# Query factors after their differences, staggered state-space work, and gates beside the last group

### Which function is being tuned?

```python
log_a = jax.nn.log_sigmoid((gate_lr @ w_gate_up + b_gate).astype(F32)) / GLA_GATE_NORM
gc = jnp.cumsum(to_chunks(log_a, GLA_HEADS), axis=3)
...
diff = jnp.where(causal[:, :, None], g_[:, :, :, None, :] - g_[:, :, None, :, :], -jnp.inf)
scores = jnp.einsum('bhik,bhijk->bhij', q_, jnp.exp(diff) * k_[:, :, None, :, :])
```

```python
y_b = mamba2_branch(z, xbc, dt_raw, conv_w[i], conv_b[i], dt_bias[i], a_log[i],
                    d_skip[i], ssm_norm_g[i])
gates = jax.nn.sigmoid(gate_logits + b_gates[i])
gate_a, gate_b = jnp.split(gates, 2, axis=-1)
merged = gate_a * (y_a @ w_proj_a[i]) + gate_b * (y_b @ w_proj_b[i])
x = x + merged @ w_out[i]
```

### Which lines change?

In linear attention the query factor of a level (`query`) is issued one slot after its difference (`front`), and ScalarE copies the filler's products out one product later (`act_late`). In the state-space inputs, the copies, taps and silus of a tile come one or two products after it. In a head, the segment differences come before the copy of the decays, and the multiplication by CB (`weights`) comes after the states. The second branch's first six gate products become the last group's filler, the other two come behind that group's norm sums, and all eight gates get tiles of their own (`GATE3`); the high and low halves of the branch's 16 tiles, now kept from tile 54 on, are made partly earlier.

```diff
--- before.py
+++ after.py
@@ -274,6 +274,7 @@
         self.GD = list(range(20, 28)) + list(range(36, 40)) + list(range(16, 20))
         self.Y = [32, 33, 34, 35, 56, 69, 57, 58]
         self.GATE = [24, 25, 26, 27, 67, 68, 70, 71]
+        self.GATE3 = [48, 49, 50, 51, 52, 53, 70, 71]
         self.gcols = m.small[:, 224:288].rearrange("p (q b h) -> p q b h", q=4, h=HEADS)
         self.gcol_bg = m.small[:, 288:304].rearrange("p (b h) -> p b h", h=HEADS)
 
@@ -937,16 +938,17 @@
                           U, um)
         last_norm = iter(())
         for g in range(MG):
-            following = self.pe_ssd_inputs(e, g + 1, U, um) if g + 1 < MG else iter(())
+            following = self.pe_ssd_inputs(e, g + 1, U, um) if g + 1 < MG else self.pe_late_gates(e, range(6), U, um)
             pump(self.pe_ssd_group(e, g, last_norm), following, 1.1)
             drain(following)
             last_norm = self.pe_group_norm(e, g)
-        drain(last_norm)
+        next(last_norm)
+        drain(self.pe_late_gates(e, range(6, KD), U, um))
         for f in range(KD):
-            self.pe_gated(e, f, 1, "w_proj_b_3", lambda k: (r(48 + k), r(32 + k)), lambda k: VE.at("yb3_low", k),
-                          range(2 * KD), U, um)
+            drain(self.pe_product(e, "lin", ("p3", 1, f), "w_proj_b_3", f, lambda k: (r(54 + k), r(32 + k)),
+                                  lambda k: VE.at("yb3_low", k), range(2 * KD)))
         after = self.pe_residual_sums(e, "out3", "var", None, True)
-        for f, _ in enumerate(self.pe_linear(e, "out3", "w_out_3", range(8), lambda k: (r(64 + k), r(24 + k)),
+        for f, _ in enumerate(self.pe_linear(e, "out3", "w_out_3", range(8), lambda k: (r(self.GATE3[k]), r(24 + k)),
                                              lambda k: VE.at("merged_low", k))):
             after(f)
         drain(self.pe_feed_forward(e, "mlp", [("up", "w_mlp_up_3", 0)], 32, "w_mlp_down_3",
@@ -996,6 +998,12 @@
     def pe_ssd_inputs(self, e, g, U, um):
         for j, (f, _, _) in enumerate(self.ssd_tiles(g)):
             yield from self.pe_product(e, "lin", ("ssd", g, j), "w_in_3", f, U, um)
+            yield
+
+    def pe_late_gates(self, e, fs, U, um):
+
+        for f in fs:
+            yield from self.pe_product(e, "lin", ("g3", 1, f), "w_in_3", 72 + f, U, um)
             yield
 
     def pe_gated(self, e, f, branch, proj, src, ready, kts, U, um):
@@ -1111,6 +1119,16 @@
             AC.after(e).activation(dst(f), self.bank(st, f), func, scale=scale).then_inc(
                 AC.sem, AC.mark(st, f, frees=(st, f)))
             yield
+
+    def act_late(self, e, products):
+
+        for i, (st, f, _, _) in enumerate(products):
+            self.act_highs(e, st, f)
+            yield
+            if i:
+                self.act_copy_out(e, products[i - 1][0:2], *products[i - 1][2:4])
+            yield
+        self.act_copy_out(e, products[-1][0:2], *products[-1][2:4])
 
     def act_token_major(self, e, st, dst):
         AC = self.AC
@@ -1335,9 +1353,9 @@
         drain(self.act_token_major(e, "gv", lambda b: t(36 + b)))
 
         def att_inputs():
-            yield from self.act_linear(e, "gr2", range(12, 16), lambda f: t(28 + f), ACT.Silu, fine=True)
-            yield from self.act_linear(e, "aq", range(16, 20), lambda f: t(41 + f), ACT.Copy, fine=True)
-            yield from self.act_linear(e, "ak", range(20, 24), lambda f: t(41 + f), ACT.Copy, fine=True)
+            yield from self.act_late(e, [("gr2", f, t(28 + f), ACT.Silu) for f in range(12, 16)] +
+                                     [("aq", f, t(41 + f), ACT.Copy) for f in range(16, 20)] +
+                                     [("ak", f, t(41 + f), ACT.Copy) for f in range(20, 24)])
             yield from self.act_token_major(e, "av", lambda b: t(65 + b))
         fill = att_inputs()
         pump(self.act_gla(e), fill, 1.0)
@@ -1624,19 +1642,27 @@
             self.act_gated(e, f, 0, VE.at("gated", 0, f - 1) if f else VE.at("ya3_low", KD - 1))
         last_norm = iter(())
         for g in range(MG):
-            following = self.act_ssd_inputs(e, g + 1) if g + 1 < MG else iter(())
+            following = self.act_ssd_inputs(e, g + 1) if g + 1 < MG else self.act_late_gates(e, range(6))
             pump(self.act_ssd_group(e, g, last_norm), following, 1.1)
             drain(following)
             last_norm = self.act_group_norm(e, g)
-        drain(last_norm)
-        for k in range(2 * KD):
-            e.wait_ge(*VE.at("yb3", k))
+        def high(k):
+            e.wait_ge(*VE.at("yb3" if k >= 2 * KD - 2 else "ssd_gated", 2 * KD - 1))
             e.wait_ge(*PE.at("ssd_y", MH - 1))
-            AC.after(e).activation(r(48 + k), t(32 + k), ACT.Copy).then_inc(AC.sem, AC.mark("yb3_high", k))
+            AC.after(e).activation(r(54 + k), t(32 + k), ACT.Copy).then_inc(AC.sem, AC.mark("yb3_high", k))
+        next(last_norm)
+        for k in range(6):
+            high(k)
+        next(last_norm)
+        for k in range(6, 10):
+            high(k)
+        drain(self.act_late_gates(e, range(6, KD)))
+        for k in range(10, 2 * KD):
+            high(k)
         for f in range(KD):
-            self.act_gated(e, f, 1, VE.at("gated", 1, f - 1) if f else VE.at("yb3_low", 0))
+            self.act_highs(e, "p3", 1, f)
             e.wait_ge(*VE.at("merged", f))
-            AC.after(e).activation(r(64 + f), t(24 + f), ACT.Copy).then_inc(AC.sem, AC.mark("merged_high", f))
+            AC.after(e).activation(r(self.GATE3[f]), t(24 + f), ACT.Copy).then_inc(AC.sem, AC.mark("merged_high", f))
         for f in range(KD):
             self.act_highs(e, "out3", f)
             self.act_square(e, "out3", "var", f, t(f), VE.at("out3", "res", f))
@@ -1670,10 +1696,12 @@
@@ -1685,11 +1713,39 @@
                     e.wait_ge(*VE.at("ssd_conv", g, j - 2))
                 elif g:
                     e.wait_ge(*VE.at("ssd_conv", g - 1, j + 2))
-                AC.after(e).activation(self.S[ch % 2], self.bank("ssd", g, j), ACT.Copy).then_inc(
+                AC.after(e).activation(self.S[j % 2], self.bank("ssd", g, j), ACT.Copy).then_inc(
                     AC.sem, AC.mark("ssd_raw", g, j, frees=("ssd", g, j)))
-                e.wait_ge(*VE.at("ssd_conv", g, j))
-                AC.after(e).activation(dst, dst, ACT.Silu).then_inc(AC.sem, AC.mark("ssd_in", g, j))
-            yield
+        for j in range(6):
+            self.act_highs(e, "ssd", g, j)
+            yield
+            if j:
+                out(j - 1)
+            if 0 <= j - 2 < 4:
+                dst = tiles[j - 2][1]
+                e.wait_ge(*VE.at("ssd_conv", g, j - 2))
+                AC.after(e).activation(dst, dst, ACT.Silu).then_inc(AC.sem, AC.mark("ssd_in", g, j - 2))
+            yield
+        out(5)
+
+    def act_late_gates(self, e, fs):
+        PE, AC, VE = self.PE, self.AC, self.VE
+
+        def out(f):
+            e.wait_ge(*PE.at("g3", 1, f))
+            if f < 6:
+                e.wait_ge(*VE.at("ssd_done", MG - 2))
+            else:
+                e.wait_ge(*PE.at("ssd_y", MH - 1))
+            AC.after(e).activation(self.t(self.GATE3[f]), self.bank("g3", 1, f), ACT.Sigmoid,
+                                   bias=self.v("b_gates_3", 8 + f)).then_inc(
+                AC.sem, AC.mark("g3", 1, f, frees=("g3", 1, f)))
+        for f in fs:
+            self.act_highs(e, "g3", 1, f)
+            yield
+            if f > fs[0]:
+                out(f - 1)
+            yield
+        out(fs[-1])
 
     def act_gated(self, e, f, branch, ready):
         AC = self.AC
@@ -2235,6 +2291,9 @@
                 e.wait_ge(*PE.at("gla_level", h - 2, li + 4))
             VE.after(e).tensor_tensor(x.rearrange("p (b s) -> p b s", s=2 * s), g3, ref, ALU.subtract).then_inc(
                 VE.sem, VE.mark("gla_diff", h, li))
+
+        def query(h, li):
+            x = E[h % 2][li % 2]
             e.wait_ge(*AC.at("gla_e", h, li))
             if li == 0:
                 e.wait_ge(*AC.at("gq", h))
@@ -2254,6 +2313,7 @@
             VE.after(e).tensor_tensor(wide(SCORES[h]), wide(self.bank("gla_diag", h)), self.masked("ident"),
                                       ALU.mult).then_inc(VE.sem, VE.mark(frees=("gla_diag", h)))
             for li in range(len(LEVELS)):
+                query(h, li)
                 if li + 1 < len(LEVELS):
                     front(h, li + 1)
                 yield
@@ -2454,20 +2514,29 @@
             self.dve_gated(e, f, 0, t(24 + f))
         last_norm = iter(())
         for g in range(MG):
-            following = self.dve_ssd_inputs(e, g + 1) if g + 1 < MG else iter(())
+            following = self.dve_ssd_inputs(e, g + 1) if g + 1 < MG else self.dve_late_gates(e, range(6))
             pump(self.dve_ssd_group(e, g, last_norm), following, 1.1)
             VE.here("ssd_done", g)
             drain(following)
             last_norm = self.dve_group_norm(e, g)
+        def low(k):
```

(52 more changed lines are left out.)

### Where does the old version spend its time?

One profiled execution on the slowest core, in us unless ns is written; L12 is line 12 of the kernel. 1 busy time (PEld: TensorE's weight loads), 2 busy tenths in 40 slices (PEclk: granted clock), 3 DMA queues, 4 the chain that ended last, 5 costly groups with the idle time before them and its releaser, 6 DMA issues.

```text
span 4048.8 us, 40053 instructions
## 1 busy us (share of the span) xinstructions
PE 3635.1 (90%) x15628; PEld 2807.3 (69%) x15628; DVE 2113.8 (52%) x2792; ACT 1450.6 (36%) x1806; POOL 293.2 (7%) x152
## 2 busy tenths in 40 slices
PE   7999688888999886799999899979998888898998
PEld 5887566576888565566776588856776665686886
DVE  7555699754333436566432433344457777534443
ACT  2322326433222444366222232234334554323222
POOL 3000000000000143222222000000000000000000
PEclk9999899899999887799999999989999998998999
DMA  7563122222332110111111232322221111222322
GB/s 291 182 195 122 52 65 71 78 73 69 98 99 90 52 63 32 37 63 45 47 55 50 76 99 95 97 65 68 79 78 51 48 52 42 68 93 68 96 97 73
DMA packets 94109, 331.52 MB, mean 82 GB/s; under 512 B 10448, under 2 KB 11600, under 8 KB 93664
## 3 DMA queue, kind: packets, MB, share of 16 engines
q1 hardware_dynamic: 92336, 325.68, 24.6%
q10 hardware_dynamic: 1584, 3.28, 0.2%
HBM read 326.82 MB, written 2.10 MB: 81 GB/s over the span
## 4 chain that ended last, share of the span: by engine, by line
PE 68%; DVE 22%; ACT 8%; issue 1%; DMA 0%; POOL 0%; DVEq 0%; SPq 0%; ACTq 0%; POOLq 0%
PE bank L372 17%; PE bank L373 16%; PE bank L374 16%; DVE work L1961 7%; PE bank L417 3%; PE bank L441 2%; PE bank L442 2%; DVE weight_ring_low L1767 2%; PE bank L443 2%; PE bank L376 2%; PE bank L820 2%; DVE scratch L1865 2%; DVE work L2568 1%; ACT weight_ring_high L1100 1%; ACT L1713 1%
## 5 line engine op out<-in xcount | busy, mean ns | idle before, releaser
L372 PE MATMUL bank<-work_split,weight_ring_high 128*128 128x512 f32 x3664 | 1496.5, 408 | 107.1 <-DVE weight_ring_low L1767 92.3
L373 PE MATMUL bank<-work_split,weight_ring_high 128*128 128x512 f32 x3664 | 1446.3, 395 | 0.0
L374 PE MATMUL bank<-work_split,weight_ring_low 128*128 128x512 f32 x3664 | 1444.6, 394 | 0.0
L372 PEld LDWEIGHTS bank<-work_split,weight_ring_high 128*128 128x128 f32 x3664 | 700.6, 191 | 325.8 <-issue 95.1
L1767 DVE TENSOR_TENSOR weight_ring_low<-weight_ring,weight_ring_high 128x1024 fp32r<-128x1024 f32 (+1 forms) x452 | 547.5, 1211 | 562.0 <-ACT weight_ring_high L1100 549.6
L373 PEld LDWEIGHTS bank<-work_split,weight_ring_high 128*128 128x128 f32 x3664 | 701.7, 192 | 151.8 <-issue 14.2
L374 PEld LDWEIGHTS bank<-work_split,weight_ring_low 128*128 128x128 f32 x3664 | 699.5, 191 | 150.8
L1100 ACT ACTIVATE weight_ring_high<-weight_ring 128x1024 fp32r<-128x1024 f32 (+1 forms) x528 | 554.7, 1051 | 685.5 <-PE bank L374 475.0
L1767 POOL TENSOR_TENSOR weight_ring_low<-weight_ring,weight_ring_high 128x1024 fp32r<-128x1024 f32 x76 | 189.5, 2493 | 853.4 <-ACT weight_ring_high L1100 445.0
L441 PE MATMUL bank<-work_split,weight_ring_high 128*128 128x512 f32 x448 | 182.3, 407 | 64.0 <-DVE work_split L1854 44.4
L1961 DVE SCALAR_TENSOR_TENSOR work<-work,vector_columns 128x511 f32<-128x511 f32 (+7 forms) x258 | 192.2, 745 | 9.1
(11 more groups left out here) (347 smaller groups left out, 3288.8 us busy)
## 6 DMA issues: line engine op xcount, KB each, us to landing
weight_ring<-weights SPq DMA_DIRECT2D x504, 512.0 KB, 3.3
work<-ada_w_T SPq DMA_DIRECT2D x72, 512.0 KB, 4.3
weight_ring<-weights SPq DMA_DIRECT2D x24, 384.0 KB, 3.0
weight_ring<-weights SPq DMA_DIRECT2D x24, 256.0 KB, 2.6
work<-x SPq DMA_DIRECT2D x4, 512.0 KB, 11.5
work<-rel_rows ACTq DMA_DIRECT2D x8, 256.0 KB, 3.1
out<-work SPq DMA_DIRECT2D x1, 2048.0 KB, 6.2
constant_columns<-constants SPq DMA_DIRECT2D x1, 1408.0 KB, 9.1
```

Of the source, the lines that this page charges most:

```text
L372: e.matmul(bank, pair(w[0], at), x, start=first, stop=False)
L373: e.matmul(bank, pair(w[0], at), x_low, start=False, stop=False)
L374: last = e.matmul(bank, pair(w[1], at), x, start=False, stop=end)
```

### What were the times without the change?

| | before |
|---|---|
| median of 3 runs (lowest to highest) | 4047.24 us (4044.26 to 4048.85) |
| profiled execution: time, span | 4050.57 us, 4048.8 us |
| mean granted TensorE clock | 0.947 |
| PE, PEld busy | 3635.1 us (90%), 2807.3 us (69%) |
| DVE, ACT, POOL busy | 2113.8 us (52%), 1450.6 us (36%), 293.2 us (7%) |
| chain that ended last | PE 68%, DVE 22%, ACT 8% |

### Did it help?

| | before | after |
|---|---|---|
| median | 4047.15 us (4044.26 to 4048.85, 4 runs) | 3927.12 us (3926.67 to 3929.36, 4 runs) |
| span of the profiled execution | 4048.8 us | 3925.1 us |
| mean granted clock | 0.947 | 0.959 |

A forecast was written before the change was run, and what follows sets the result against it. The prediction took TensorE, starved by waits, to set the pace where the change acts. It summed 27 us (last group and gates), 22 us (middle groups) and 8 us (linear attention) to 57 us, giving 3990 us, range 3955 to 4022 us.

The forecast's parts named there:

- 27 us for the last group and its gates: Last state-space group and eight gates: six gates as filler turn 95 us into 68 us, saving about 27 us.
- 22 us for the seven middle groups: Middle state-space groups: about half of the other 43 us of TensorE's waits for VectorE comes back, 22 us.
- 8 us for linear attention: Linear attention: differences issued ahead shorten the loop of waits for exponentials and key factors, counted as 8 us.
- TensorE sets the pace: Where the change acts: TensorE is the bound but starved; in a middle group idle for 8 of 62 us.
- half of its waits for a head: Middle groups: TensorE's waits for VectorE at a head's first matmuls, 43 us outside the last group; 22 us returns.
- states issued while ScalarE makes the exponential: Heads of the groups: one of two things credited together with giving back 22 us of TensorE's waits.
- taps and silus that no longer stop both streams: State-space inputs: no stop until a product is done; second of two things credited together with 22 us.
- differences ahead of the query factors: Linear attention: issuing differences ahead shortens the loop where VectorE waits 42.0 us for exponentials; counted as 8 us.
- The discount: Linear attention: query factor immediately before its level and GpSimd's weight units in the loop hold the gain to 8 us.
- the row that the prediction used: Linear attention: profile row with TensorE waiting 27.1 us for key factors.
- the 6.7 us wait for a weight's low half: After the gates: TensorE waits 6.7 us for a low half standing behind other VectorE work; counted within the 95 us.
- The way to the other side: Late copies and query factors eat the last group's gain, cost 1 us per some 50 levels and heads; 4065 us; slower 0.03.

### Why was the prediction wrong?

The prediction said 3990 us (3955 to 4022 us) from three terms: 27 us for the last group and its gates, 22 us for the seven middle groups, 8 us for linear attention, 57 us in all. The kernel took 3927.12 us, 120 us less. The direction and the three places were right; two terms were much too small, and a premise behind the larger miss was wrong. Tried one at a time (the tail by taking it out of the changed kernel), the parts add up to nearly the whole: the stagger of the state-space inputs 79.8 us, the new order in a head 4.2 us the wrong way, the query factor's place 23.0 us, the tail 20.2 us, together 118.8 us.

**Middle groups, 22 us forecast, 71.6 us measured: the main cause of the outcome, and the step that failed.** The prediction began with "TensorE sets the pace", saw it idle for 8 of 62 us in a group, gave back half of its waits for a head, and put a change of the clock at nothing. That treats TensorE's busy time as a floor. Before the change VectorE and ScalarE set the pace: ScalarE held a silu until VectorE's taps were done, and the next head's exponential, which VectorE needed next, stood behind that silu. With the staggering of the inputs alone the kernel took 3968.87 us, 79.8 us less, and the seven groups went from 434.4 to 359.0 us. Moving nothing but that silu behind the next tile's copy brought 57.7 of these 75.4 us. In the whole change nearly all of TensorE's idle time in the groups went, 48.7 of 56.9 us, where the forecast had 22. The floor was not a floor either: the same 1670 matmuls of the groups were busy for 377.5 us at a granted clock of 0.95 and for 354.6 us at 1.00. Even without one idle microsecond the stretch could not have gone under 377 us at the old clock; once the waits were gone the clock rose and it went to 363 us. Those 22.9 us of busy time followed from the waits' going: with extra matmuls put into the waits of the kernel before, the clock was 1.00, VectorE's waits were the same, and the groups took 442.8 us: a higher clock did not by itself make that loop faster.

**The cause named for that term was half wrong.** The prediction credited two things, states issued while ScalarE makes the exponential, and taps and silus that no longer stop both streams. The second is more than all of it, and even there the stop that the prediction named, the one until a product is done, was the smaller: the silu's stop for the taps was worth 57.7 of the 75.4 us. The new order in a head, alone, took the groups from 434.4 to 438.8 us. VectorE had no wait for the exponential of a head's weights that the states could have filled, and its 58.7 us of waits for the exponential ahead of the decay copy moved to the segment differences, because the code waits for that exponential ahead of both, though the differences don't read it. Reordering work behind a wait leaves the wait where it was.

**Linear attention, 8 us forecast, 27.4 us measured.** The mechanism was right, differences ahead of the query factors; the size was off. With the query factor moved a slot behind its difference and nothing else the kernel took 4025.68 us, 23.0 us less, and VectorE's 42.0 us of waits in front of the query factors fell to 1.1 us. The discount, for a query factor that comes immediately before its level and for GpSimd's weight units in the loop, was too large. TensorE did get a new wait for query factors (15.2 us), but its waits for key factors fell from 34.6 us (27.1 us of them in the row that the prediction used) to 11.5 us. In all its idle time in the stage fell by 18.5 us, and its 738 matmuls were busy for 154.7 instead of 163.7 us as the clock rose from 0.78 to 0.83, which the forecast didn't count.

**Last group and gates, 27 us forecast, 21.4 us measured.** Right in kind. Putting the gates and the tile halves back behind the last group cost the changed kernel 20.2 us (3947.36 us). The last group with six gate products took 52.6 us against 39.4 us without; six products cost 33 us by themselves (an estimate, six times the 5.5 us of a product in a full stretch), so 20 us were hidden in it. The term was 6 us too large, which is about the 6.7 us wait for a weight's low half that it counted as gone. In its place came a wait of 6.0 us for the low halves of the branch's tiles, as TensorE's waits after the last group show:

```profile
PE bank L373 <- DVE work_split L1916: 6.0, 2, 4.7
```

**The way to the other side**, late copies and late query factors that leave TensorE waiting and bring 4065 us, did not come as a loss. In the seven groups the late copies held TensorE for 4.4 us and the late silus for 3.8 us; the late query factors' 15.2 us in linear attention were outweighed.

### What carries over to other kernels?

When an in-order engine waits for a neighbour, look at what stands behind it: a late silu held TensorE for only 3.8 us in the changed kernel, while the exponential standing behind it had cost 58 us. Look also at where the wait itself stands in the stream: swapping two instructions that both come after it moves nothing. Issue what another engine is waiting for ahead of what only finishes a tile, and leave one product's time between handing work over and asking for its result. In a stretch where TensorE is idle in short waits, don't take its busy time as the floor: its matmuls ran at a clock that those same waits had lowered.

### What did the runs show of the hardware?

ScalarE's turn from silu to exponential costs a table load of 1.28 us: in before the silu ended at 3132.28 us and the exponential began at 3133.65 us. The seven groups had 63 table loads in before and 48 in after; moving the one silu alone left them at 62. The Trainium skill, "ScalarE: Activation LUTs", section "What ACT_TABLE_LOAD costs", gives 1283 ns for the load and 2.66 us in all for a switch. The load agrees with this trace; the whole switch took 1.37 us here, and the measurement decides.

The new place of the query factor in linear attention had a second effect. Before, VectorE's query factor and GpSimd's key factor began together, since both waited for the same exponential, and GpSimd's multiplication of 128x512 by 128x512 was slow. Its line in before (minimum, median and maximum ns):

```profile
L2742 POOL TENSOR_TENSOR scratch<-work x12: 1506/1718/1766, 1482.3 to 1656.0; 128x512 f32<-128x512 f32 x12
L2742 POOL TENSOR_TENSOR work<-work x12: 1714/1724/1801, 1486.0 to 1659.7; 128x512 f32<-128x512 f32 x12
```

And in after:

```profile
L2825 POOL TENSOR_TENSOR scratch<-work x12: 1266/1316/1768, 1481.7 to 1631.0; 128x512 f32<-128x512 f32 x12
L2825 POOL TENSOR_TENSOR work<-work x12: 1262/1371/1537, 1483.6 to 1632.5; 128x512 f32<-128x512 f32 x12
```

With the query factor's new place alone these medians were 1316 and 1288 ns. VectorE's difference right behind the query factor met it too: its median was 866 ns in before and 692 ns in after. One such meeting in before, with query factor, key factor and difference:

```profile
1571.73 0.69 DVE L2241 TENSOR_TENSOR work<-work 128x512 f32<-128x512 f32 x1 [3.08 <-ACT work L1476]
1571.83 1.72 POOL L2742 TENSOR_TENSOR scratch<-work 128x512 f32<-128x512 f32 x1 [5.98 <-ACT work L1476]
1572.46 1.65 DVE L2236 TENSOR_TENSOR work<-work 128x512 f32<-128x512 f32 x1
```

The key factor began 0.1 us behind the query factor and took 1.72 instead of 1.26 us, its shortest time in after; the difference began while the key factor ran and took 1.65 instead of 0.69 us, ending 0.56 us after it. The Trainium skill, "SBUF — State Buffer", section "SBUF: two separate sides", says that of a VectorE operation with two SBUF inputs and a GpSimd operation that reads SBUF the one that starts first gets a shared pair of ports for its whole instruction and the other is blocked. These times agree. How much of the 22.1 us that linear attention gained by the query factor's place alone comes from this, and how much from the shorter waits for exponentials, was not measured apart; 24 key factors at about 0.38 us each are an estimate of 9 us of GpSimd's time.
